# Seven-product feed-forward: the up tile's second half moves to the fourth sum's place, four plain pairs, down tiles behind the seventh product

**Profile.** The page is one execution under the profiler, slowest core; times in us unless marked ns, Lnnn a source line. Parts: engine busy times, 40 slices in busy tenths (PEclk is TensorE's granted clock), DMA queues, the critical chain, the costliest instruction groups (busy, mean ns, idle before and its releaser), DMA issues.

```text
span 3568.9 us, 51647 instructions
## 1 busy us (share of the span) xinstructions
PE 3473.6 (97%) x19896; PEld 2919.4 (82%) x19896; DVE 2463.3 (69%) x4275; ACT 1512.4 (42%) x2633; POOL 196.0 (5%) x274
## 2 busy tenths in 40 slices
PE   9999999999999999999999999999999999999998
PEld 7777777888876888888898787889788887878897
DVE  6777776666866666787666767666676667676666
ACT  5555554223343322334444444444344444444443
POOL 0000000000000000000110000010000100000010
PEclk9999999999999999999999999999999999999999
DMA  5222223656421365645554223555355542225553
GB/s 148 81 74 73 68 72 117 225 193 213 137 71 48 117 220 196 212 145 139 148 145 116 76 66 87 138 151 143 100 133 140 148 116 84 70 81 140 138 150 103
DMA packets 210710, 448.06 MB, mean 126 GB/s; under 512 B 29297, under 2 KB 78833, under 8 KB 210481
## 3 DMA queue, kind: packets, MB, share of 16 engines
q1 hardware_dynamic: 173680, 326.60, 30.0%
q0 software_dynamic: 36800, 118.38, 13.3%
HBM read 441.88 MB, written 2.10 MB: 124 GB/s over the span
## 4 chain that ended last, share of the span: by engine, by line
PE 69%; DVE 15%; DMA 9%; ACT 4%; issue 2%; SPq 0%; DVEq 0%; ACTq 0%
PE psP L1375 14%; PE psP L1380 14%; PE psP L1376 14%; DMA s_raw<-in_gu 9%; DVE s_lo L2338 4%; PE psP L1586 3%; PE psP L1593 3%; PE psP L1587 3%; PE psS L1505 3%; PE psS L1506 3%; PE psS L1507 3%; ACT s_hi L936 2%; DVE s_raw L2333 1%; DVE s_raw L2327 1%; DVE w_lo L2048 1%
## 5 line engine op out<-in xcount | busy, mean ns | idle before, releaser
L1375 PE MATMUL psP<-h_hi,w_hi 128*128 128x512 f32 x1448 | 582.0, 402 | 15.0 <-DVE w_lo L2048 11.1
L1376 PE MATMUL psP<-h_hi,w_lo 128*128 128x512 f32 x1448 | 566.3, 391 | 0.0
L1380 PE MATMUL psP<-h_lo,w_hi 128*128 128x512 f32 x1448 | 556.4, 392 | 0.0
L817 ACT ACTIVATE w_hi<-raw 128x1024 fp32r<-128x1024 f32 (+3 forms) x400 | 329.5, 824 | 408.0 <-PE psP L1380 408.0
L1375 PE MATMUL psP<-a_hi,w_hi 128*128 128x512 f32 x1248 | 488.7, 392 | 1.2 <-ACT a_hi L1328 1.2
L1376 PE MATMUL psP<-a_hi,w_lo 128*128 128x512 f32 x1248 | 486.5, 390 | 0.0
L1380 PE MATMUL psP<-a_lo,w_hi 128*128 128x512 f32 x1248 | 485.1, 392 | 0.0
L2048 DVE TENSOR_TENSOR w_lo<-raw,w_hi 128x1024 fp32r<-128x1024 f32 (+3 forms) x400 | 373.5, 934 | 105.8 <-ACT w_hi L817 102.4
L2338 DVE TENSOR_TENSOR s_lo<-s_raw,s_hi 128x1024 fp32r<-128x1024 f32 (+1 forms) x304 | 330.3, 1089 | 113.9 <-ACT s_hi L936 113.9
L823 ACT ACTIVATE ybuf<-psP 128x512 f32<-128x512 f32 (+1 forms) x249 | 148.1, 595 | 578.5 <-PE psP L1380 577.1
L936 ACT ACTIVATE s_hi<-s_raw 128x1024 fp32r<-128x1024 f32 (+1 forms) x304 | 286.4, 945 | 170.5 <-DVE s_raw L2333 121.4
(11 more groups left out here) (381 smaller groups left out, 6377.7 us busy)
## 6 DMA issues: line engine op xcount, KB each, us to landing
s_raw<-in_gu SPq DMA_DIRECT2D x380, 256.0 KB, 3.8
adaw<-in_ada POOLq DMA_DIRECT2D x96, 768.0 KB, 5.8
raw<-in_gu SPq DMA_DIRECT2D x112, 512.0 KB, 3.7
s_raw<-in_gu POOLq DMA_DIRECT2D x152, 256.0 KB, 5.8
raw<-in_down SPq DMA_DIRECT2D x128, 256.0 KB, 2.9
raw<-in_qkv SPq DMA_DIRECT2D x40, 512.0 KB, 3.6
raw<-in_mix_in SPq DMA_DIRECT2D x34, 512.0 KB, 3.6
raw<-in_qkv SPq DMA_DIRECT2D x64, 256.0 KB, 3.0
```

The costliest lines, as they stand in the source:

```text
L817: nc.scalar.activation(w_hi[:, s, 0:cols], raw[:, s, 0:cols], copy).then_inc(hi_done, 1)
L1375: nc.tensor.matmul(psP[:, s, :], hi, rhs[0](kt), start=(n == 0), stop=False)
L1376: nc.tensor.matmul(psP[:, s, :], lo, rhs[0](kt), start=False, stop=False)
L1380: mm = nc.tensor.matmul(psP[:, s, :], w_hi[:, s, kt * P:kt * P + P], rhs[1](kt), start=False, stop=(n == K - 1))
```

**Timings so far.**

| what | value |
|---|---|
| median of 3 runs | 3571.93 us (3567.27 to 3572.22) |
| profiled execution: its own time | 3570.89 us |
| profiled execution: span | 3568.9 us, mean granted clock 0.994 |
| PE (matmul) busy | 3473.6 us, 97% |
| PEld (weight load) busy | 2919.4 us, 82% |
| DVE busy | 2463.3 us, 69% |
| ACT busy | 1512.4 us, 42% |
| POOL busy | 196.0 us, 5% |
| moved by DMA | 448.06 MB, mean 126 GB/s |

**Reference program.**

```python
D_MODEL, SEQ, DEPTH, D_FF, FFN_RESIDUAL = 1024, 512, 2, 2816, 0.5

def swiglu_2(h, w_gu, w_down):
    g, u = jnp.split(h @ w_gu, 2, axis=-1)
    return (jax.nn.silu(g) * u) @ w_down

def second_block(x, c, ...):
    for l in range(DEPTH):
        mod = jnp.split(c_act @ w_ada[l] + b_ada[l], N_MOD, axis=-1)
        h = modulate(rms_norm_2(x, ffn1_norm[l]), mod[0], mod[1])
        x = x + FFN_RESIDUAL * (1 + mod[2])[:, None, :] * swiglu_2(h, ffn1_w_gu[l], ffn1_w_down[l])
        ...
        h = modulate(rms_norm_2(x, ffn2_norm[l]), mod[6], mod[7])
        x = x + FFN_RESIDUAL * (1 + mod[8])[:, None, :] * swiglu_2(h, ffn2_w_gu[l], ffn2_w_down[l])
    return rms_norm_2(x, final_norm)
```

**Modification.** A22 (the second half of the up tile) takes the place of S4 instead of that of A11, so that it is loaded once S4's group G2 is split, and the split of A22 waits for the third product (which reads S4) instead of the first. A11 and S1 are loaded together, up to two pairs ahead; their group becomes the first, and their split waits for the fifth product of the pair before instead of the fourth. The first group now holds A11 and S1, the second S2 and S4. The wait for G2 stands before the sixth product. The split of S3 and A12 (G3) moves to the start of its own pair. The down tiles of a pair, of which one stood between the third and the seventh product, all stand behind the pair's last product. Four pairs of each stage are plain instead of three, so 18 instead of 19 are made by seven products, and the parts are 4, 4, 4, 3, 3, 4 instead of 3, 4, 4, 4, 3, 4. The token sums begin one plain pair later. In the closing tiles of a stage ScalarE takes the squares and VectorE only adds them.

```diff
 KT = D // P
 FT = 22
 PARTS = ((0, 8), (8, 7), (15, 7))
-SEVEN_PARTS = ((0, 3), (3, 4), (7, 4), (11, 4), (15, 3), (18, 4))
+SEVEN_PARTS = ((0, 4), (4, 4), (8, 4), (12, 3), (15, 3), (18, 4))
 PLAIN = SEVEN_PARTS[0][1]
...
 A11, S1, S2, S4, S3, A12 = range(6)
-A22 = A11
+A22 = S4
 PRODUCTS = (("A", A11, "b11"), ("E", S1, "t1"), ("A", S2, "t2"), ("E", S4, "b22"), ("A", S3, "t3"), ("B", A12, "b21"), ("A", A22, "t4"))
 P1, P5, P6, P3, P7, P2, P4 = range(1, 8)
-G2, G1, G3, G4 = range(1, 5)
+G1, G2, G3, G4 = range(1, 5)
 C1, C2, C3, C5 = 0, 1, 2, 3
 RING = 3
 EPS = 1e-6
...
 
 
         t_summed, t_high, t_low = sem("t_summed"), sem("t_high"), sem("t_low")
+        tail_squared = sem("tail_squared")
 
         LAST = (N_f1, 2)
 
...
                     f0, nf = SEVEN_PARTS[n]
                     load(one(F.down, l * KT + m)[:, f0 * P:(f0 + nf) * P], nf * P)
 
-                def load_s1(q):
+                def load_a11_s1(q):
                     if q < PAIRS:
                         if F.pair(l, q):
                             sp.wait_ge(*s_low.at(low(q - 1, G1)))
+                            sp.wait_ge(*s_summed.at(2 * F.pair(l, q - 1) + 1))
                         sp.dma_start(s_raw[:, S1, :], up_of(q)[:, 0:T]).then_inc(s_landed["s1"].sem, 16)
-
-                def load_a11(q):
-                    if q < PAIRS:
-                        if F.pair(l, q):
-                            sp.wait_ge(*s_low.at(low(q - 1, G4)))
                         sp.dma_start(s_raw[:, A11, :], gate_of(q)[:, 0:T]).then_inc(s_landed["a11"].sem, 16)
 
                 def load_s3_a12(q):
...
 
                 def load_a22(q):
                     if q < PAIRS:
-                        sp.wait_ge(*s_low.at(low(q, G1)))
+                        sp.wait_ge(*s_low.at(low(q, G2)))
                         sp.dma_start(s_raw[:, A22, :], up_of(q)[:, T:2 * T]).then_inc(s_landed["a22"].sem, 16)
...
                 sp.wait_ge(F.norm.acc_ready, F.norm.turns(l) + 1)
-                load_s1(0)
-                load_a11(0)
+                load_a11_s1(0)
                 load_s3_a12(0)
-                for _ in range(4):
+                for _ in range(3):
                     down_load()
+                load_a11_s1(1)
+                down_load()
                 load_a22(0)
-                load_s1(1)
-                load_s3_a12(1)
-                for _ in range(2 * PLAIN - 4):
+                for _ in range(2):
                     down_load()
                 for q, (_, _, tiles) in enumerate(frames):
-                    load_a11(q + 1)
-                    down_load()
+                    load_s3_a12(q + 1)
+                    load_a11_s1(q + 2)
                     load_a22(q + 1)
-                    load_s1(q + 2)
-                    load_s3_a12(q + 2)
-                    for _ in tiles[1:]:
+                    for _ in tiles:
                         down_load()
                 while down:
                     down_load()
...
                 def highs_2(q):
                     act.wait_ge(*s_summed.at(2 * F.pair(l, q) + 2))
                     if q:
-                        product_done(q - 1, P3)
+                        product_done(q - 1, P4)
                     highs_of(S2, 2)
...
                     if q:
-                        product_done(q - 1, P4)
+                        product_done(q - 1, P5)
                     highs_of(A11, 2)
 
                 def highs_3(q):
...
 
                 def highs_4(q):
                     act.wait_ge(*s_landed["a22"].at(16 * (F.pair(l, q) + 1)))
-                    product_done(q, P1)
+                    product_done(q, P3)
                     highs_of(A22, 1)
...
 
+                plain_pair()
                 token_highs(0)
...
                 plain_pair()
+                highs_1(0)
                 highs_2(0)
-                highs_1(0)
-                highs_3(0)
                 plain_pair()
                 for q, (n, f, tiles) in enumerate(frames):
                     more = q + 1 < PAIRS
+                    highs_3(q)
                     if q < 2:
...
                     copied(q, P1, "A", C1)
-                    highs_4(q)
                     copied(q, P5, "E", C5)
                     copied(q, P6, "A", C2)
-                    pos.step()
-                    ahead()
+                    highs_4(q)
+                    if more:
+                        highs_1(q + 1)
                     copied(q, P7, "A", C3)
-                    if more:
-                        highs_2(q + 1)
                     act.wait_ge(*s_joined.at(3 * F.pair(l, q) + 3))
                     nc.scalar.activation(st_c[:, q % 2, C1:C1 + 2, :], st_c[:, q % 2, C1:C1 + 2, :], ACT.Silu).then_inc(s_silu.sem, 1)
                     if more:
-                        highs_1(q + 1)
+                        highs_2(q + 1)
                     act.wait_ge(*s_gated.at(2 * F.pair(l, q) + 2))
...
                         .then_inc(s_a_high.sem, 1)
-                    if more:
-                        highs_3(q + 1)
-                    for _ in tiles[1:]:
+                    for _ in tiles:
                         pos.step()
...
                 for m in range(KT - 1):
+                    act.wait_ge(evac_done, pos.count(RING + 1))
+                    nc.scalar.activation(acc[:, :] if m == 0 else tb[:, m % 2, :], xT[:, m, :], ACT.Square).then_inc(tail_squared, 1)
                     pos.step()
                     ahead()
                 residual(True, KT - 1, N, next_l, None)
...
                     if q == 0:
                         pe.wait_ge(t_low, 2 * HK * (F.turn(l) + 1))
                     product(P5)
+                    pe.wait_ge(*s_low.at(4 * pair + G2))
                     pe.wait_ge(*s_copied.at(4 * pair + 1))
...
                     product(P3)
-                    for d, m in tiles[:1]:
-                        if d > a_waited:
-                            pe.wait_ge(F.a_ready, l * FT + sum(SEVEN_PARTS[d]) + 1)
-                            a_waited = d
-                        down(d)
                     pe.wait_ge(*s_low.at(4 * pair + G3))
                     pe.wait_ge(*s_copied.at(4 * pair + 3))
                     product(P7)
...
                     pe.wait_ge(*s_low.at(4 * pair + G4))
                     pe.wait_ge(*s_copied.at(4 * pair + 4))
                     product(P4)
-                    for d, m in tiles[1:]:
+                    for d, m in tiles:
+                        if d > a_waited:
+                            pe.wait_ge(F.a_ready, l * FT + sum(SEVEN_PARTS[d]) + 1)
+                            a_waited = d
                         down(d)
                 pe.wait_ge(F.a_ready, l * FT + FT + 1)
                 for m in range(KT):
...
 
                     dve.wait_ge(*s_landed["a11"].at(16 * (F.pair(l, q) + 1)))
                     dve.wait_ge(*s1_added.at(16 * (F.pair(l, q) + 1)))
+                    if F.pair(l, q):
+                        dve.wait_ge(*s_low.at(4 * F.pair(l, q) - 4 + G2))
                     v.tensor_tensor(s_raw[:, S2, :], s_raw[:, A11, :], s_raw[:, S1, :], ALU.add).then_inc(s_summed.sem, 1)
...
                     dve.wait_ge(*s_summed.at(2 * F.pair(l, q) + 1))
+                    if F.pair(l, q):
+                        dve.wait_ge(*s_low.at(4 * F.pair(l, q) - 4 + G4))
                     v.tensor_tensor(s_raw[:, S4, :], s_raw[:, A12, :], s_raw[:, S2, :], ALU.add).then_inc(s_summed.sem, 1)
 
                 def lows(q, group, first, n):
...
                     pos.step()
 
                 chain.link(v.tensor_tensor(shift_step[:, :], sh(HK, HK), sh(0, HK), ALU.subtract))
+                plain_pair(0)
                 token_sums(0)
...
                 token_lows(1)
-                plain_pair(0)
+                plain_pair(1)
                 token_sums(2)
...
                 token_lows(3)
-                plain_pair(1)
+                plain_pair(2)
                 sum_2(0)
+                lows(0, G1, A11, 2)
                 sum_4(0)
                 lows(0, G2, S2, 2)
-                lows(0, G1, A11, 2)
-                lows(0, G3, S3, 2)
-                plain_pair(2)
+                plain_pair(3)
                 for q, (n, f, tiles) in enumerate(frames):
                     more = q + 1 < PAIRS
-                    lows(q, G4, A22, 1)
-                    gate_late(q)
-                    added(tiles[0][1])
-                    ahead()
+                    lows(q, G3, S3, 2)
                     if more:
                         sum_2(q + 1)
+                    gate_late(q)
+                    lows(q, G4, A22, 1)
+                    if more:
+                        lows(q + 1, G1, A11, 2)
+                        sum_4(q + 1)
                     up_late(q)
-                    if more:
-                        sum_4(q + 1)
                     gate_early(q)
+                    activated(q)
                     if more:
                         lows(q + 1, G2, S2, 2)
```

(27 more changed lines are left out.)

**Forecast.** The prediction took TensorE, busy for 97% of the span, to bound the kernel. It summed 3571.9 - 38 (waits) + 4 (plain pairs) - 5.6 (tail) = 3532 us, range 3520 to 3556, with chance 0.84 of faster.

**Effect.** Run time went down by 2.5%.

The changed kernel takes 3482.51 us (median of 4 runs, 3480.02 to 3486.06) against 3572.07 us beside it: 0.9751 of the time before, 95% interval 0.9734 to 0.9768. The profiled executions' spans are 3568.9 us and 3481.7 us, 87.2 us apart.

A forecast was written before the change was run, and what follows sets the result against it.

The forecast's parts named there:

- The mechanism: Feed-forward pairs: the next pair's first product needs A11, whose place the fourth product's weights hold until the pair's end; TensorE waits 45.5 us.
- The loop through S3's place: S3's place, loaded then added to by a 5.8 us DMA: 1.3 us longer than each pair, 3619 us; slower 0.10.
- 38 us of the 45.5 to go: TensorE's waits for weight sums' low parts: 38 us go, about 7 stay at stage starts and pairs with short down tiles.
- The plain pair: One pair per stage becomes plain: 11.0 us against 10.1, about 1 us a stage, 4 us in all added.
- The tail: Six tiles: VectorE needs 18.0 us, TensorE 16.6; squares on ScalarE return about 1.4 us a stage, 5.6 in all.

**Why the prediction was wrong.**

**The cause of the gain.** The kernel went from 3572.07 to 3482.51 us mainly because VectorE and ScalarE split the weight groups in another order, with the weight sums and SyncE's loads in the order that goes with it. In the old order two things held up the next pair's first product. One was a cycle of split, load, adding DMA, sum and next split; in one pair of the second stage it took 17.2 us where TensorE needs 14.2. The other needs no DMA: in VectorE's list the sum of a down tile, both weight sums and the second group's split stand ahead of the first group's split, and the first product waits for that one. With S1's adding DMA left out, which shortens the cycle, the pairs still lost 46.1 of 74.5 us. In the new order they lose nothing: every matmul starts 0.12 or 0.23 us behind the one ahead. The clearest comparison keeps four plain pairs, A22 in A11's place and the down tiles behind the last product: 3580.55 us with the old order, 3481.77 with the new one.

Four plain pairs and the new parts had a share in this. With them and the later token sums, but the old order, the kernel takes 3535.62 us, and its pairs lose 52.9 us instead of 74.5. About 18 us of the gain came from the token sums moved behind the first plain pair: with them back in front TensorE's stretch of plain tiles is 18.2 us longer, and the changed kernel takes 3497.63 us, 15.1 more.

**The mechanism: half right.** The prediction said that the shared place of A11 and A22 tied the next pair's first product to this pair's end, and that the new place and both down tiles behind the last product would free it. The waits were indeed for those splits. But in the new order neither the place nor the down tiles were needed: with A22 in its old place the kernel takes 3481.77 us, with one down tile back inside the pair 3485.54 us. In the old order, putting the down tiles behind even cost time: 3580.55 us against 3535.62. The chains of the slow runs show which positions in VectorE's list cost time: the first group's split behind the second's and a down tile's sum, or A22's split behind two down tiles, with the load of A11 waiting for it. Exchanging only the first two groups gave 24 of about 99 us between the old and the new order with the down tiles behind (3556.41 us). That the rest is the position of the third and fourth groups is read from the chain of that run, where a round took 17.2 us against the 15.6 of TensorE, and was not isolated. The run with the whole new order also has other positions of the sums, another order of SyncE's loads, and the closing squares on ScalarE, which gained nothing (see below). A11's load alone took 6.3 us of that round, while loads of its kind took 3.3 us in the median of the changed kernel; what loads close together add to the round was not separated from the order. The new place with the old order was not run, nor the new order with the old place and a down tile inside. The loop through S3's place that the prediction named as the way to slower did not form: in the changed kernel no pair starts late.

**The failed step: "38 us of the 45.5 to go".** The profile's row of TensorE's waits for the low parts of the weight sums gives 45.5 us in the kernel before. The prediction took this for all that the pairs lost and expected 38 of it back, with about 7 to stay at the stage starts and in pairs with short down tiles. Counted by the starts of TensorE's matmuls the pairs lost 74.5 us, and all of it went. Of the 48 us by which the forecast gain fell short, 36.5 are this term. The row falls short mainly for three reasons. A 512-column matmul is drawn 0.39 us long while its follower may start after 0.23, so each stall hides about 0.16 us behind a drawn end; the row has 45 waits, but 64 of the 72 pairs that follow another started 0.2 us late or more. The matmul behind a stall has its own follower about 0.1 us late. And in two places, 26 and 15 product matmuls ran 0.21 us apart instead of 0.12. The Trainium skill says in Perfetto Trace Analysis (Per-instruction lifecycle, Tensor Engine Instruction) that a matmul's end is estimated by the profiler and not observed; this trace fits that, with starts 0.23 us apart under records 0.39 us long.

**A term that was missing: 18 us.** The waits among the plain tiles of the kernel before (3.76 us in the first stage, 2.4 to 2.5 in the others) did not appear in the sum, although the diff moves the token sums that stood in front of them. By starts they cost 18.0 us in the four stages (149.9 us for 576 matmuls that take 131.9 at 0.229), against 11.1 us in the row of waits, mostly because the matmuls behind three of the four waits ran at half pace.

**The plain pair: right.** 4 us were forecast for making one more pair a stage plainly. By starts, 4 x 48 matmuls at 0.229 us are 44.0 us and 4 x 84 at 0.1196 are 40.2: 3.8 us.

**The tail: wrong, 5.6 us that did not come.** The prediction took VectorE's 18.0 us for six closing tiles of a stage as VectorE's own limit, and expected 5.6 us back from squares on ScalarE. With them there the six tiles take 18.04 us: VectorE now waits for ScalarE's weight split, which stands behind the square (0.7 to 1.2 us a tile). The closing tiles and the norm together changed by +1.4 us over four stages, beyond nine down matmuls a stage that moved there from the pairs.

The sum with the measured terms: -74.5 (pairs) - 18.0 (plain tiles) + 3.8 (plain pair) + 1.4 (tail) - 1.7 (switches between products and down tiles that fell away with the tile inside the pair) + 1.8 (the rest of the kernel, the remainder) = -87.2 us, as far as the spans differ.

**What to carry to other kernels.**

Count a stalled TensorE by the distance of its matmuls' starts against an undisturbed stretch of the same shapes; idle time and rows of waits gave 45.5 us here where 74.5 were lost. Where engines work in a fixed order and places are loaded again, write the cycle down (split, load, add, sum, split) and add it up against the time of one round: a cycle of 17.2 us where TensorE needs 14.2 to 15.6 loses in every round, and cutting it can need nothing but another order of the same instructions. Price on their own the moves that look like companions of a change (here the token sums, 18 us).

**What the hardware showed that was not expected.**

TensorE's clock fell after single waits. The kernel before has one wait among the plain tiles of each of the four stages: 3.76, 2.46, 2.44 and 2.40 us. Behind the first three the granted clock fell to 0.50, behind the last it did not. The view by stretches, ahead of and behind the first wait and, as the last row, behind the fourth (us, PE busy, PEld, DVE, ACT and POOL busy, granted clock, DMA share, GB/s):

```profile
1606.00:1613.00 7.00, 7.00 (x32) 5.66 (x31) 6.59 (x18) 2.52 (x4) 0.30 (x1) 1.00 0.48 149
...
1618.00:1620.50 2.50, 2.50 (x6) 2.02 (x7) 2.43 (x4) 0.00 (x1) 0.00 (x0) 0.50 0.63 139
1620.50:1635.00 14.50, 14.50 (x64) 11.91 (x64) 13.06 (x23) 8.32 (x13) 0.00 (x0) 0.99 0.15 42
...
3209.50:3212.00 2.50, 2.38 (x10) 1.99 (x11) 2.43 (x5) 0.24 (x1) 0.43 (x1) 1.00 0.92 145
```

The granted clock behind the first wait is 0.50, 1.2 of 2.4 GHz, and the matmuls of 512 columns start 0.43 us apart instead of 0.23; behind the fourth it is 1.00. The Trainium skill says in TensorE: Matmul & The Clock Gate (Part 1: The HAM clock gate) that a gate gives the array half or full rate by how busy it has been; the two levels in these rows agree.

The landing times of the same 256 KB moved with the schedule. The accumulating DMAs took 5.8 us in the median before, 6.4 us with the down tiles behind in the old order, and 4.1 us in the changed kernel; the mean rate over the span was about the same before and after (126 and 128 GB/s). With the down tiles behind in the old order SyncE issued seven loads within 5 us in the pair looked at, and A11's, the one that the cycle waits for, was the last of them and took 7.2 us. That this crowding made them slow was not tried by itself.
